# The q and k projections as seven block products

### What does this kernel compute?

```python
hmix = modulate(x, sh1, sc1)
proj = jnp.einsum('btd,dn->btn', hmix, p['w_in']) + p['b_in']
widths = [D_RNN, D_RNN, GLA_DK, GLA_DK, GLA_DV, GLA_DV, GLA_RANK, D_MODEL]
rx, ry, q, k, v, gg, alr, gate_a, gate_b = jnp.split(proj, offs, axis=-1)
...
hr, h_last = rg_lru(xc, h0, ...)        # from rx, runs ahead of q and k
y_a = hr.astype(x.dtype) * jax.nn.gelu(ry)
...
o, S_new = gla_fn(qh, kh, vh, lah, S0.astype(F32))
merged = jax.nn.sigmoid(gate_a) * (y_a @ p['p_a']) + jax.nn.sigmoid(gate_b) * (y_b @ p['p_b'])
```

### Which lines change?

q and k become the first two of nine tiles computed by seven products. Their sums of the input and of q's weights are formed on VectorE inside the recurrences of channels 3, 4 and 5 and ahead of channel 7's; k's sums while q's products run. For these two tiles the four weight sums have buffers that nothing else of the stage uses. In all nine tiles product TWO (which closes the first bank) goes ahead of product SEVEN, VectorE no longer waits for SEVEN before the next tile's first sums, and a part of the modulation rows is no longer written to DRAM, the rest earlier.

```diff
-MERGE = (("ga", 1), ("gb", 0), ("gb", 1), ("pa", 0), ("pa", 1), ("pb", 0), ("pb", 1))
+BLOCKS = (("q", 0), ("k", 0), ("ga", 1), ("gb", 0), ("gb", 1), ("pa", 0), ("pa", 1), ("pb", 0), ("pb", 1))
+MERGES = 2
-ONE, SIX, FIVE, SEVEN, TWO, THREE, FOUR = range(1, PRODUCTS + 1)
+ONE, SIX, FIVE, TWO, SEVEN, THREE, FOUR = range(1, PRODUCTS + 1)
...
-    jobs += [("qk", c) for c in range(8)] + [("al", 0)] + [("la", c) for c in range(HEADS)]
+    jobs += [("al", 0)] + [("la", c) for c in range(HEADS)]
...
+        early_lhs = [v_samp.rearrange("p (k n) -> p k n", k=4), last_sum.rearrange("p k n -> p (k n)")[:, 0:1024]
+                     .rearrange("p (k n) -> p k n", k=4)] + [Z0_pairs[:, :, 256 * j:256 * j + 256] for j in range(2)]
+        early_rhs = [area(TB + 3584 + 1040 * j, 4, HALF) for j in range(2)] + [area(B + 4160 + 1040 * j, 4, HALF) for j in range(2)]
...
+            sp.wait_ge(mod_ready, 4 + 4 * (12 - EARLY_MOD))
+            sp.dma_start(mod_dram[:, 2 * D:6 * D], mod_sb[0:9, 2 * D:6 * D]).then_inc(mod_out, 16)
...
-            sp.dma_start(mod_dram, mod_sb[0:9, :]).then_inc(mod_out, 16)
```

ScalarE:

```diff
-            for c in range(8):
-                await_job(sc, ("qk", c))
-                sc.activation(halves(Q[:, c, :]), two_halves(("qk", c)), ACT.Identity,
-                              bias=fp[:, c, R_BIN + 2:R_BIN + 3]).then_inc(freed(("qk", c)), 1)
+            for s in range(MERGES):
+                dst, c0 = merged(s)
+                sc.wait_ge(product_done, PRODUCTS * s + ONE)
+                if s:
+                    sc.wait_ge(c_taken, 2 * s)
+                sc.activation(u2, product_bank(s, 0), ACT.Copy).then_inc(p1_copied, 1)
+                sc.wait_ge(product_done, PRODUCTS * s + TWO)
+                for j in range(2):
+                    ins = sc.activation(dst[:, c0 + j, EARLY_T], product_bank(s, 0)[:, j, :], ACT.Identity,
+                                        bias=fp[:, c0 + j, R_BIN + 2:R_BIN + 3])
+                ins.then_inc(c11_taken, 1)
```

VectorE:

```diff
+            def early_tile(s):
...
+                v.wait_ge(p1_copied, s + 1)
+                take_product(s, SIX)
+                link(v.tensor_tensor(u2, u2, product_bank(s, 1), ALU.add))
+                take_product(s, FIVE)
+                place(high, LATE_T, product_bank(s, 2))
+                v.sem_inc(p_taken, 1)
+                if s + 1 < MERGES:
+                    near_sums(s + 1)
+                take_product(s, SEVEN)
+                link(v.tensor_tensor(dst[:, high, LATE_T], dst[:, high, LATE_T], product_bank(s, 3), ALU.add))
+                v.sem_inc(p_taken, 1)
+                take_product(s, THREE)
+                place(low, LATE_T, product_bank(s, 2))
+                v.sem_inc(c_taken, 1)
+                if s + 1 < MERGES:
+                    far_sums(s + 1)
+                take_product(s, FOUR)
+                place(high, EARLY_T, product_bank(s, 3))
+                v.sem_inc(c_taken, 1)
...
                 link(v.scalar_tensor_tensor(th[:], rg["sq"][j][:], 1.0, th[:], ALU.add, ALU.mult))
                 v.sem_inc(th_ready, 1)
+                if c == 3:
+                    near_rhs(0)
+                if c == 4:
+                    middle_rhs(0)
+                    far_rhs(0)
+                if c == 5:
+                    near_sums(0)
                 v.wait_ge(sqrt_ready, c + 1)
...
+            far_sums(0)
             recur(KD - 1)
-
+            for s in range(MERGES):
+                early_tile(s)
+            v.wait_ge(c11_taken, MERGES)
```

TensorE (`sums_of(s)` gives the early buffers for q and k):

```diff
-            for g in range(2):
+            def block_products(s):
+
+                x = {"q": hT, "k": hT, "ga": hT, "gb": hT, "pa": A, "pb": G}[BLOCKS[s][0]]
+                lhs, rhs = sums_of(s)
...
                 w = weight_tile()
-                for c in range(4 * g, 4 * g + 4):
-                    project(("qk", c), w, (c % 4) * P, P, hT)
-                last_of_tile(("qk", 4 * g + 3))
...
+                product(s, 0, w[:, 0:4, 0:256], x[:, 0:4, EARLY_T], True)
...
+                pe.wait_ge(sums_ready, 2 * s + 1)
+                product(s, 1, lhs[1], rhs[1], True)
...
+                product(s, 2, lhs[0], rhs[0], True)
+                pe.wait_ge(p1_copied, s + 1)
+                product(s, 0, w[:, 4:8, 0:256], x[:, 4:8, EARLY_T], False)
...
+                if s:
+                    pe.wait_ge(c_taken, 2 * s)
+                pe.wait_ge(sums_ready, 2 * s + 2)
+                product(s, 3, lhs[2], rhs[2], True)
+                pe.wait_ge(p_taken, 2 * s + 1)
+                product(s, 2, lhs[3], x[:, 4:8, LATE_T], False)
+                pe.wait_ge(p_taken, 2 * s + 2)
+                product(s, 3, w[:, 4:8, 256:512], rhs[3], False)
+                pe.wait_ge(product_done, PRODUCTS * (s + 1))
+                tile_used()
+
+            for s in range(MERGES):
+                block_products(s)
```

More of the change, by code:

```diff
@@ L66 @@
 WT = KD * 512
-MERGE = (("ga", 1), ("gb", 0), ("gb", 1), ("pa", 0), ("pa", 1), ("pb", 0), ("pb", 1))
+BLOCKS = (("q", 0), ("k", 0), ("ga", 1), ("gb", 0), ("gb", 1), ("pa", 0), ("pa", 1), ("pb", 0), ("pb", 1))
+MERGES = 2
 PRODUCTS = 7
-ONE, SIX, FIVE, SEVEN, TWO, THREE, FOUR = range(1, PRODUCTS + 1)
-AFTER_PA = PRODUCTS * 5
-AFTER_PB = PRODUCTS * 7
+ONE, SIX, FIVE, TWO, SEVEN, THREE, FOUR = range(1, PRODUCTS + 1)
+AFTER_PA = PRODUCTS * 7
+AFTER_PB = PRODUCTS * 9
 R_C = 0
@@ L297, in build @@
         lhs_sum = [area(B + 4160 + 1024 * j, 4, 256) for j in range(4)]
-        rhs_sum = [area(TB + 1040 * j, 4, HALF) for j in range(3)] + [keep(4, HALF)]
+        last_sum = keep(4, HALF)
+        Z0_pairs = area(Z0, 4, 2 * NT)
+        rhs_sum = [area(TB + 1040 * j, 4, HALF) for j in range(3)] + [last_sum]
+        early_lhs = [v_samp.rearrange("p (k n) -> p k n", k=4), last_sum.rearrange("p k n -> p (k n)")[:, 0:1024]
+                     .rearrange("p (k n) -> p k n", k=4)] + [Z0_pairs[:, :, 256 * j:256 * j + 256] for j in range(2)]
+        early_rhs = [area(TB + 3584 + 1040 * j, 4, HALF) for j in range(2)] + [area(B + 4160 + 1040 * j, 4, HALF) for j in range(2)]
+        assert TB + 3584 + 2080 <= 6 * WT + 2048
         u2 = keep(2, HALF)
@@ L503, in freed, with slots_after, product_bank, sums_of @@
             return slot_free[INDEX[job] % 3]
[L505 to L509, removed]
+        def slots_after(*jobs):
+            return [INDEX[job] % 3 for job in jobs] + [3]
+        PRODUCT_SLOT = {False: slots_after(("ra", 7), ("ri", 7), ("mod", 11)), True: slots_after(("ot", 3), ("ga", 3), ("ot", 4))}
+        def product_bank(s, b):
+            at = 2 * PRODUCT_SLOT[s >= MERGES][b]
+            return ps[:, at:at + 2, 0:HALF]
+        def sums_of(s):
+            return (lhs_sum, rhs_sum) if s >= MERGES else (early_lhs, early_rhs)
         def merged(s):
-            name, g = MERGE[s]
+            name, g = BLOCKS[s]
+            if s < MERGES:
+                return Q, 4 * s
             return (Z if name in ("ga", "pa") else Q), 4 * g
@@ L558, in _ @@
             load_late_mod(11)
-            for n in range(MOD_TILES + 5, MOD_TILES + 8):
+            load_tile(MOD_TILES + 5)
+            sp.wait_ge(mod_ready, 4 + 4 * (12 - EARLY_MOD))
+            sp.dma_start(mod_dram[:, 2 * D:6 * D], mod_sb[0:9, 2 * D:6 * D]).then_inc(mod_out, 16)
+            for n in range(MOD_TILES + 6, MOD_TILES + 8):
                 load_tile(n)
@@ L572, in load_state @@
                 sp.dma_start(st[b % 2], t["state_gla"][0, b].rearrange("h k v -> k h v")).then_inc(st_in[b % 2], 16)
-            sp.wait_ge(mod_ready, 4 + 4 * (12 - EARLY_MOD))
-            sp.dma_start(mod_dram, mod_sb[0:9, :]).then_inc(mod_out, 16)
             load_tile(MOD_TILES + 8)
@@ L1017, in _ @@
                 merge_gate("ga", c)
-            for s in range(len(MERGE)):
+            for s in range(MERGES, len(BLOCKS)):
                 sc.wait_ge(product_done, PRODUCTS * s + ONE)
[L1021 to L1024, removed]
+                sc.wait_ge(c_taken, 2 * s)
+                sc.activation(u2, product_bank(s, 0), ACT.Copy).then_inc(p1_copied, 1)
+                if BLOCKS[s][0] not in ("ga", "gb"):
                     continue
                 dst, c0 = merged(s)
-                row = R_BIN + (5 if MERGE[s][0] == "ga" else 6)
+                row = R_BIN + (5 if BLOCKS[s][0] == "ga" else 6)
                 bias = [fp[:, c, row:row + 1] for c in range(c0, c0 + 4)]
@@ L1030, in _ @@
                 for j in range(2):
-                    ins = sc.activation(dst[:, c0 + j, EARLY_T], product_bank(0)[:, j, :], ACT.Sigmoid, bias=bias[j])
+                    ins = sc.activation(dst[:, c0 + j, EARLY_T], product_bank(s, 0)[:, j, :], ACT.Sigmoid, bias=bias[j])
                 ins.then_inc(c11_taken, 1)
@@ L1221, in _, with lhs_quarters, rhs_quarters @@
             v.tensor_scalar_mul(lam[:, 5, :], lam[:, 3, :], -8.0).then_inc(lam_ready, 1)
+            SOURCE = {"q": hT, "k": hT, "ga": hT, "gb": hT, "pa": A, "pb": G}
+            def lhs_quarters(s):
```

(211 more changed lines are left out.)

### What did one profiled run look like?

How to read it: one execution, slowest core, us unless ns; L and a number is a source line. 1 busy time by engine, 2 the same in 40 slices (tenths; PEclk the granted TensorE clock), 3 DMA queues, 4 the chain that set the end, 5 groups by cost and what they waited for, 6 DMA issues and landing times.

```text
span 1293.5 us, 23461 instructions
## 1 busy us (share of the span) xinstructions
PE 1072.1 (83%) x8706; PEld 733.1 (57%) x8707; DVE 392.4 (30%) x706; ACT 289.2 (22%) x526; POOL 142.8 (11%) x294
## 2 busy tenths in 40 slices
PE   5899999999899999999999857878885565556666
PEld 2687878744666788888845633545553232233332
DVE  4416362043445343436565520101110000000006
ACT  2257283050111401100032211212221111111112
POOL 0100000000000000000010022333333111112300
PEclk9999999989899999999999887989999777778877
DMA  9745431301545411244150875999999999999933
GB/s 365 241 148 193 176 127 34 111 33 66 164 130 179 131 65 65 96 153 159 66 217 30 318 284 202 382 424 419 415 421 422 424 423 428 424 424 425 422 147 154
DMA packets 70288, 307.46 MB, mean 238 GB/s; under 512 B 8279, under 2 KB 17704, under 8 KB 52149
## 3 DMA queue, kind: packets, MB, share of 16 engines
q1 hardware_dynamic: 64970, 296.21, 58.2%
q0 software_dynamic: 5152, 10.18, 2.2%
q10 hardware_dynamic: 108, 0.26, 0.1%
HBM read 295.20 MB, written 15.54 MB: 240 GB/s over the span
## 4 chain that ended last, share of the span: by engine, by line
PE 63%; DMA 20%; issue 5%; DVE 5%; SPq 5%; ACT 2%; DVEq 0%; POOL 0%; POOLq 0%; ACTq 0%
PE ps L1775 18%; DMA mem<-in_we_up 17%; PE ps L1994 13%; PE ps L2148 10%; PE ps L2080 4%; PE ps L1908 4%; PE ps L2157 4%; SPq L534 2%; PE ps L1932 1%; PE ps L2250 1%; PE ps L2140 1%; DMA mem<-in_state_gla 1%; SPq L548 1%; PE ps L2206 1%; DMA mem<-in_w_mod 1%
## 5 line engine op out<-in xcount | busy, mean ns | idle before, releaser
L2148 PE MATMUL ps<-mem 128*32 128x256 f32 x3008 | 212.0, 442 | 142.9 <-DMA mem<-in_we_up 109.1
L1775 PE MATMUL ps<-mem 128*128 128x260 f32 (+1 forms) x1184 | 271.3, 388 | 6.1 <-ACTq L933 3.8
L1775 PEld LDWEIGHTS ps<-mem 128*128 128x128 f32 (+1 forms) x1184 | 222.0, 190 | 51.9 <-issue 11.0
L2148 PEld LDWEIGHTS ps<-mem 128*32 128x32 f32 x3008 | 123.8, 127 | 214.8 <-issue 184.7
L1994 PE MATMUL ps<-mem 128*128 128x260 f32 x784 | 173.5, 383 | 1.8 <-PE ps L1994 1.8
L1994 PEld LDWEIGHTS ps<-mem 128*128 128x128 f32 x784 | 148.3, 190 | 26.7 <-issue 4.1
L1696 DVE TENSOR_TENSOR mem<-mem,ps 64x256 f32<-64x256 f32 x47 | 19.9, 423 | 394.1 <-ACT mem L1102 394.1
L2157 PE MATMUL ps<-mem 128*32 128x256 f32 x1504 | 92.6, 387 | 7.1 <-issue 6.7
L806 POOL DMA_INDIRECT pair_scratch<-mem x47 | 47.8, 1017 | 333.6 <-DVE mem L1689 333.6
L1112 ACT ACTIVATE mem<-mem 128x256 f32<-128x256 f32 x47 | 28.2, 600 | 186.6 <-POOL mem L802 186.6
L2157 PEld LDWEIGHTS ps<-mem 128*32 128x32 f32 x1504 | 44.9, 111 | 40.3 <-issue 16.9
(11 more groups left out here) (330 smaller groups left out, 977.2 us busy)
## 6 DMA issues: line engine op xcount, KB each, us to landing
mem<-in_we_gate SPq DMA_DIRECT2D x32, 2048.0 KB, 26.4
mem<-in_we_up SPq DMA_DIRECT2D x32, 2048.0 KB, 30.2
mem<-in_we_down SPq DMA_DIRECT2D x32, 2048.0 KB, 25.4
mem<-in_w_in SPq DMA_DIRECT2D x14, 2048.0 KB, 8.8
mem<-in_w_mod SPq DMA_DIRECT2D x8, 2048.0 KB, 8.5
mem<-in_w_mod SPq DMA_DIRECT2D x8, 1024.0 KB, 19.1
out<-mem SPq DMA_DIRECT2D x13, 512.0 KB, 5.3
mem<-v_scratch SPq DMA_DIRECT2D x8, 512.0 KB, 4.3
```

What stands on the lines that cost most here:

```text
L1775: ins = pe.matmul(out[0:m, h, 0:HALF], w[:, k, col:col + m], src[:, k, h * HALF:(h + 1) * HALF], start=(k == 0), stop=(k == KD - 1))
L2148: ins = pe.matmul(ps[CAP * q:CAP * q + CAP, 2 + j, 0:QD], xT[j][:, k, :], w[:, k, (q % 2) * QD:(q % 2 + 1) * QD], start=(k == 0), stop=(k ...
```

### How long did it take before?

| | |
|---|---|
| median of 3 runs | 1289.27 us (1286.51 to 1291.29) |
| profiled execution, its own time | 1295.29 us |
| its span | 1293.5 us |
| TensorE matmul busy | 1072.1 us, 83% |
| VectorE busy | 392.4 us, 30% |
| ScalarE busy | 289.2 us, 22% |
| HBM traffic | 295.20 MB read, 15.54 MB written |
| chain that ended last | PE 63%, DMA 20%, issue 5%, DVE 5% |
| of it, line 1775 (plain projections) | 18% |
| of it, line 1994 (block products) | 13% |
| of it, load of the experts' `we_up` | 17% |

### Did it help?

The edit hardly moved the run time (-0.36%).

| | before | after |
|---|---|---|
| median, runs of one comparison | 1288.96 us (13 runs, 1286.48 to 1291.29) | 1285.8 us (13 runs, 1280.84 to 1288.94) |
| ratio after to before | | 0.9964, 95% interval 0.9952 to 0.9977 |
| span of the profiled execution | 1293.5 us | 1279.1 us |
| TensorE matmul busy | 1072.1 us | 1062.1 us |
| VectorE busy | 392.4 us | 415.8 us |

The kernel got faster by 0.36%, which is 4.6 us of 1288.96 (3.0 to 6.2 by the interval); the two medians lie 3.2 us apart. The two profiled executions lie 14.4 us apart. That is three times as much, and the first thing to explain is where the rest comes from.

The account below looks back on a forecast made before the run. The prediction took TensorE to bound the kernel where the change acts, through the q and k projections. It summed 1289.3 - 7.0 (128 matmuls down to 112) + 0.3 (VectorE overruns) = 1282.6 us, range 1279 to 1287.

Parts of the forecast that it names:

- no wait opens inside the two tiles: q and k on TensorE: no new wait, as the last recurrence ends near 205.4 us, before the third product (about 206).
- The price on VectorE: Eight long sums, about 2.5 us a pair, in gaps of 2.92, 2.47 and 2.26 us; 0.1 to 0.4 us goes back.
- the term 0.3 us for what goes back: Added to the forecast time for VectorE sums overrunning their gaps, out of a stated 0.1 to 0.4 us.
- That the gain reaches the end: Everything behind q and k is released by that chain, so the load-bound tail with the experts' weights starts earlier too.
- The exchange of products TWO and SEVEN: In the seven later blocks, exchanging two products removes no visible wait: 0.
- The way to slower: Slow SBUF reads make sums overrun each gap by 2 to 3 us, delaying convolutions: about 1292 us; slower given 0.04.
- The odds: Whole kernel: faster by over 0.5% (below 1282.8 us) 0.53, within 0.5% 0.43, slower 0.04.

### Why was the prediction right or wrong?

The change makes q and k by seven block products each; the forecast was 1282.6 us, 6.7 us less, with 1279 to 1287 as range. The measured 1285.8 us lies in it. The gain was smaller than forecast: 4.6 us by the ratio (3.0 to 6.2). Six further runs of the same kernel gave a ratio of 0.9954, which is 5.9 us (3.2 to 8.5).

**The main cause of the gain** is 16 matmuls fewer on the path that sets the end. From q's first matmul to the next job TensorE took 57.19 us before and 50.24 after, 6.95 us less. The prediction took 25.10 us for each of the two tiles, from those that the kernel already computed so, and got 50.2. That step was right, and all five profiles of the kernel after and its variants have 50.24 or 50.28 us. So was the claim that no wait opens inside the two tiles: matmuls fill 24.76 and 24.80 us of them.

**The price on VectorE.** Said: long sums of about 1.25 us, pairs of 2.5 us, in gaps of 2.92, 2.47 and 2.26 us; 0.1 to 0.4 us of the gain goes back, through the convolution for which TensorE waits. Measured: 1.22 to 1.24 us for a sum, recurrences resumed 0.08 and 0.37 us late, TensorE's wait 1.64 to 2.01 us. With TensorE's idle filled, so that only the lateness acts, q starts 0.36 us late. For the lateness alone the 0.1 to 0.4 us are right, at the upper end. Smaller steps missed without harm. The overrun of channel 5's pair was put at 0.1 us, and with what it inherited it was 0.37. The pair in the 2.26 us gap was put at 0.3 us over and delayed the last recurrence by 0.89. The fourth pair, in channel 3's recurrence, was given no gap; it had 0.76 us and made that recurrence 1.95 us late, ahead of 24 us of idle time.

**The step that failed** is the term 0.3 us for what goes back: it left out TensorE's clock. Behind 2.0 us of idle the granted clock was 0.54 and the eight gate instructions took 3.67 us, where behind 1.64 us of idle they took 2.02 at 1.00. With the same sums formed in an idle stretch of 22 us of VectorE's, the idle was 1.64 us again, the clock 1.00, and q started 1.10 us earlier; with four matmuls of no use in the gap and VectorE still late, the clock stayed at 1.00 and q started 0.74 us earlier. So 1.1 us went back, 0.36 for lateness and 0.74 for the clock, and not 0.3. The Trainium skill, "TensorE: Matmul & The Clock Gate" (Part 1), says that the clock has two states, 1.2 and 2.4 GHz, that the lower one is the default and that activity releases it. The granted clock of 0.54 behind 2.0 us of idle, and of 1.00 with the idle filled, agrees. The moment isn't fixed: in one of the runs the granted clock was still 0.81 in the first 1.7 us of the gate products and 0.50 behind that.

**That the gain reaches the end** held as far as the intervals between fixed points of the traces show: 5.83 us are saved at the small decay job behind q and k. From there to the scan it is 89.72 to 92.16 us over all profiles, without a pattern by kernel. From the scan's second chunk to the first expert's products both kernels take the same to within 0.3 us, 393.58 and 393.88. Behind that, the part of the experts scatters more than the change moves: 533.18 and 538.89 us in two executions of the kernel before, 536.25 and 536.60 in two of the kernel after, 532.58 to 539.70 in its variants. The 5.83 us lie inside both measured intervals. Whether the 1.2 us between them and the 4.6 are scatter or a loss near the end isn't settled; the 5.9 us of the second comparison need no loss. A candidate is TensorE's wait behind the experts' loop, 6.23 and 5.96 us in the profiles of the kernel before, 8.47 and 8.64 in those of the kernel after. Adding four tiny matmuls at the start of the changed kernel's TensorE program didn't bring it down (9.06 us); in the kernel before with 48 added it was 8.48 us and the time 0.27% longer (0.05 to 0.50%). In the changed kernel with TensorE's idle filled it was 6.27 us. What sets it is open.

**The exchange of products TWO and SEVEN** in the seven later tiles was forecast at 0: a tile every 25.10 us in both kernels. Right.

**The way to slower** asked for sums that read SBUF more slowly than short operations and overrun each gap by 2 to 3 us, each delaying a convolution that TensorE waits for. The sums took what was forecast (1.22 to 1.24 us). One pair did make its recurrence 1.95 us late, but ahead of idle time; the one lateness that TensorE met was 0.37 us.

The odds gave slightly more to a gain above 0.5% than below. The net at the decay job is 5.83 of 1289 us, 0.45%; with TensorE's idle filled it is 6.53, 0.51%. So the missed clock term was about enough to put the change's own saving on the other side of the bound. The measured saving was 0.23 to 0.48% in one comparison and 0.25 to 0.66% in the other, so the times don't resolve that difference.

### What carries over to other kernels?

Work moved into the gaps of a helper engine has to fit with room to spare, or go where nobody waits: here four sums fitted a 22 us idle stretch at no cost, and the same sums in gaps of 2.5 us cost 1.1 us, three times their overrun. When TensorE waits between dense jobs, price a longer wait with the clock at which it comes back; here four dummy matmuls in the wait were enough to keep it up. To size a change of 5 us in a kernel that scatters by 8, compare intervals between landmarks in two or three traces of each kernel, not the spans.

### What was unexpected of the hardware?

- TensorE's clock fell behind an idle of only 2.0 us between dense stretches in all three profiles that had it (gate products 3.67, 3.60 us; in the third 2.85 us and the job behind them 2.73 instead of 1.94), and in none of the four with 1.63 to 1.65 us.
- At the scan's first products the clock fell in one profile of the kernel before and not in the other (first chunk 16.16 and 12.83 us), and likewise for the kernel after (12.83 and 16.16): 3.33 us on a path that nothing hides. Over all eight profiles it fell in six. TensorE's idle just ahead was 1.94 and 2.06 us in the two where it stayed up, and 2.02, 2.05, 2.13, 2.23, 2.40 and 2.73 us in the six where it fell. So near 2 us both outcomes occur here; the idle itself changes a little from one execution to the next.
- TensorE waited 6.0 to 9.1 us behind the experts' loop with no semaphore as cause, in two sizes. The Trainium skill, "Runtime: NRT & Kernel Launch" (Instruction fetch mechanics), says that a taken branch out of the fetched window makes the engine fetch before it goes on. An instruction packet of 16 KB falls inside that wait in all five profiles that have the long one, but also in one with the short one (6.27 us), and in neither of the kernel before (6.23 and 5.96 us). So a packet alone doesn't make the wait long, and no run here shows that packets are its cause.
